# Hybrid decoder trunk on 8 cores: another DRAM layout of x and the output, and another order of groups, taps and memory squares

## The diff under test

The host lays out x and the output so that a pair of chunks is contiguous in DRAM (512 KB); before, each partition had a row of 16 KB of all eight chunks, of which a pair took 4 KB. All four pairs of the first tile are issued on the queue of SyncE; before, ScalarE's queue took two of them. Each of the first two weight chunks waits for two pairs of the first tile; before, the first waited for nothing and the second for all four. At a layer's start the query and key groups stand ahead of the value groups and wait for one normalised chunk at a time. In the attention slots taps are taken ahead of block pieces, the squares of the memory come two slots later and their total one slot later.

```diff
--- before.py
+++ after.py
@@ -190,8 +190,8 @@
             for t in range(NT):
                 if l == 0 and t == NT - 1:
                     conv_first(8, 0, 8)
-                groups = [("v", (s, l, hh, t), base + W_V + hh) for hh in range(4)]
-                groups += [("qk", (s, l, 0, which, t), base + W_QK + which) for which in range(2)]
+                groups = [("qk", (s, l, 0, which, t), base + W_QK + which) for which in range(2)]
+                groups += [("v", (s, l, hh, t), base + W_V + hh) for hh in range(4)]
                 for n, (kind, key, c) in enumerate(groups):
                     if first and t + 1 < NT:
                         if n == 0:
@@ -246,7 +246,7 @@
 
             def background(slot, free):
 
-                for work in (blocks, taps, turns):
+                for work in (taps, blocks, turns):
                     while work and work[0][0] <= slot and work[0][1] <= free + 0.3:
                         _, cost, item = work.popleft()
                         p.add(*item)
@@ -302,9 +302,9 @@
                     block_end(slot, u + 1)
                 if slot and fill[slot - 1][0] == "conv_u":
                     p.add("tap", fill[slot - 1][1])
-                if n_conv <= slot < n_conv + 4:
-                    p.add("mem_squares", s, l, slot - n_conv)
-                if slot == n_conv + 6:
+                if n_conv + 2 <= slot < n_conv + 6:
+                    p.add("mem_squares", s, l, slot - n_conv - 2)
+                if slot == n_conv + 7:
                     p.rows += 1
                     p.add("mem_total", s, l, 7, p.rows % 2)
                 if slot >= n_conv + 8:
@@ -501,13 +501,13 @@
 
 def build_program():
     nc = bass.Bass("TRN2", target_bir_lowering=False, dynamic_dma_scratch_size=8192)
-    xT = nc.dram_tensor("xT", [NSEQ, NT, 128, KC, TC], F32, kind="ExternalInput").ap()
+    xT = nc.dram_tensor("xT", [NSEQ, NT, KC // 2, 128, 2, TC], F32, kind="ExternalInput").ap()
     memT = nc.dram_tensor("memT", [NSEQ, 128, KC, MEM], F32, kind="ExternalInput").ap()
     pos = nc.dram_tensor("pos", [NSEQ, SEQ], I32, kind="ExternalInput").ap()
     wst = nc.dram_tensor("wst", [DEPTH * NCH, 128, KC, 128], F32, kind="ExternalInput").ap()
     consts = nc.dram_tensor("consts", [128, NCONST], F32, kind="ExternalInput").ap()
     lamg = nc.dram_tensor("lamg", [1, DEPTH * LAMG], F32, kind="ExternalInput").ap()
-    outT = nc.dram_tensor("outT", [NSEQ, NT, 128, KC, TC], F32, kind="ExternalOutput").ap()
+    outT = nc.dram_tensor("outT", [NSEQ, NT, KC // 2, 128, 2, TC], F32, kind="ExternalOutput").ap()
 
     with ExitStack() as st:
         sb = lambda n, s, d: st.enter_context(nc.sbuf_tensor(n, s, d))
@@ -584,7 +584,7 @@
         cols = lambda t: slice(t * TC, t * TC + TC)
         hcol = lambda k, t: hT[:, t * KC + k, :]
         hpair = lambda j, t: hT[:, t * KC + 2 * j:t * KC + 2 * j + 2, :]
-        xpair = lambda s, j, t: xT[s, t, :, 2 * j:2 * j + 2, :]
+        xpair = lambda s, j, t: xT[s, t, j]
         gain = lambda c, k: cst[:, c + k:c + k + 1]
         O3 = Ost[:, 0:1032].rearrange("p (n c) -> p n c", c=129)
         pair = lambda t, n: t.rearrange("p (c q) -> p c q", c=2)[:, :, 0:n]
@@ -620,7 +620,7 @@
             for kind, *a in items:
                 if kind == "setup":
                     for t in range(NT):
-                        for j in range(t == 0, KC // 2, 1 + (t == 0)):
+                        for j in range(KC // 2):
                             q.dma_start(out=hpair(j, t), in_=xpair(0, j, t)).then_inc(*h_in[t][j].at(0))
                         if t == 0:
                             q.dma_start(out=cst[:], in_=consts[:, :]).then_inc(*c_in.at("cst"))
@@ -660,7 +660,7 @@
                     (s, l, what, t), k = a[0], a[1]
                     if k % 2:
                         w.wait_ge(*xn.of((a[0], k)))
-                        q.dma_start(out=outT[s, t, :, k - 1:k + 1, :], in_=hpair(k // 2, t)).then_inc(*out_by[t][k // 2].at(s))
+                        q.dma_start(out=outT[s, t, k // 2], in_=hpair(k // 2, t)).then_inc(*out_by[t][k // 2].at(s))
                     if k == KC - 1 and s + 1 < NSEQ:
                         for j in range(KC // 2):
                             w.wait_ge(*out_by[t][j].of(s))
@@ -684,9 +684,8 @@
             for g in range(n_chunk):
                 free_after.setdefault(plan.freed_at[g], []).append(g + NSLOT)
             for g in range(NSLOT):
-                if g == 1:
-                    for j in range(KC // 2):
-                        w.wait_ge(*h_in[0][j].of(0))
+                if g < 2:
+                    w.wait_ge(*h_in[0][2 * g + 1].of(0))
                 if g == 6:
                     w.wait_ge(*h_in[2][KC // 2 - 1].of(0))
                 weights(g)
@@ -744,11 +743,13 @@
                     if last:
                         grp.value[("chunk", g)] = grp.count
 
-            def dense(kind, key, b, chunk, rhs, event):
+            def dense(kind, key, b, chunk, rhs, event, made=None):
 
                 out = bank(b, event, (kind, key))
                 wt = weights(chunk[0])
                 for k in range(KC):
+                    if made:
+                        w.wait_ge(*made(k))
                     mm = t_.matmul(out, lhsT=wt[:, k, :], rhs=rhs(k), start=(k == 0), stop=(k == KC - 1))
                 used(mm, (kind, key), chunk)
 
@@ -775,7 +776,7 @@
                     used(mm, ("v", key), chunk)
                 elif kind == "qk":
                     key, b, chunk = a
-                    dense(kind, key, b, chunk, lambda k: bX[:, k, cols(key[4])], copied)
+                    dense(kind, key, b, chunk, lambda k: bX[:, k, cols(key[4])], copied, lambda k: xn.of(((key[0], key[1], "mix", key[4]), k)))
                 elif kind in ("conv_h", "conv_u", "conv_c"):
                     key, b, chunk = a
                     dense(kind, key, b, chunk, lambda k: bX[:, k, cols(key[3])], copied if kind == "conv_h" else mult)
@@ -939,8 +940,6 @@
 
             for kind, *a in items:
                 if kind == "setup":
-                    for j in range(0, KC // 2, 2):
-                        a_.dma_start(out=hpair(j, 0), in_=xpair(0, j, 0)).then_inc(*h_in[0][j].at(0))
                     w.wait_ge(*setup.of("matrices"))
                 elif kind == "lambda":
                     w.wait_ge(*setup.of("dots"))
@@ -1377,7 +1376,7 @@
     in_maps = []
     for c in range(8):
         xs = x[2 * c:2 * c + 2]
-        xTc = np.ascontiguousarray(xs.reshape(NSEQ, NT, TC, KC, 128).transpose(0, 1, 4, 3, 2))
+        xTc = np.ascontiguousarray(xs.reshape(NSEQ, NT, TC, KC // 2, 2, 128).transpose(0, 1, 3, 5, 4, 2))
         ms = mem[2 * c:2 * c + 2]
         mTc = np.ascontiguousarray(ms.transpose(0, 2, 1).reshape(NSEQ, KC, 128, MEM).transpose(0, 2, 1, 3))
         in_maps.append(dict(xT=xTc, memT=mTc, pos=np.ascontiguousarray(positions[2 * c:2 * c + 2]),
@@ -1385,6 +1384,6 @@
     res = run_bass_kernel_spmd(nc, in_maps, core_ids=list(range(8)))
     out = np.empty((16, SEQ, D), np.float32)
     for c in range(8):
-        o = np.asarray(res.results[c]["outT"]).reshape(NSEQ, NT, 128, KC, TC)
-        out[2 * c:2 * c + 2] = o.transpose(0, 1, 4, 3, 2).reshape(NSEQ, SEQ, D)
+        o = np.asarray(res.results[c]["outT"]).reshape(NSEQ, NT, KC // 2, 128, 2, TC)
+        out[2 * c:2 * c + 2] = o.transpose(0, 1, 5, 2, 4, 3).reshape(NSEQ, SEQ, D)
     return out
```

## The computation

```python
for l in range(2):                                  # D=1024, SEQ=2048, MEM=256, per sequence
    xn = rms_norm(h, norm_mix_g[l])
    proj = xn @ w_in[l]                             # 4 heads of q, k (2x64 each), v (128); gates b, c and hc (512 each)
    q, k = rotary(q), rotary(k)
    p = causal_softmax(q @ k.T / 8)                 # two maps per head
    o = rms_norm((p[0] - lam * p[1]) @ v, subln_g) * (1 - lambda_init)
    u = c_gate * hc                                 # conv_h, conv_u
    y = b_gate * (w0 * u[t-2] + w1 * u[t-1] + w2 * u[t])   # conv_c, tap, taps
    h = h + concat(o, y) @ w_mix_out[l]
    kv = rms_norm(mem, mem_norm_g) @ w_xkv[l]       # mem_squares, mem_total, mem_normal
    h = h + cross_attention(rms_norm(h), kv, w_xq[l], w_xo[l])
    h = h + square(relu(rms_norm(h) @ w_ff1[l])) @ w_ff2[l]
out = rms_norm(h, final_g)
```

## Where the time went without the edit

| | |
|---|---|
| time, two executions | 3984.93 and 4505.83 us (median 4245.38) |
| profiled execution | 3850.94 us, span 3849.8 us |
| cores' spans | 3842.9 to 3849.8 us, clock 0.998 to 0.999 |
| TensorE matmuls | 3785.8 us busy (98%), 23008 |
| VectorE | 1965.0 us busy (51%) |
| ScalarE | 1588.4 us busy (41%) |
| GpSimd | 468.8 us busy (12%) |
| DMA | 196.24 MB, mean 51 GB/s |

### One profiled run, no edit

The page is one execution under the profiler, slowest core; times in us unless marked ns, Lnnn a source line. Parts: engine busy times, 40 slices in busy tenths (PEclk is TensorE's granted clock), DMA queues, the critical chain, the costliest instruction groups (busy, mean ns, idle before and its releaser), DMA issues.

```text
span 3849.8 us, 64502 instructions; the slowest of 8 cores (3842.9 to 3849.8 us)
## 1 busy us (share of the span) xinstructions
PE 3785.8 (98%) x23008; PEld 1903.2 (49%) x23008; DVE 1965.0 (51%) x3959; ACT 1588.4 (41%) x2398; POOL 468.8 (12%) x873
## 2 busy tenths in 40 slices
PE   7999999999999999999999999999999999999998
PEld 5555444444655544444465554444446555444444
DVE  5665454344466455443566645534354664553435
ACT  5774441113476454111457645311134764531113
POOL 1222000000022200001012220000101222000000
PEclk9999999999999999999999999999999999999999
DMA  6226312223122621323441271122311127112222
GB/s 142 32 29 95 60 14 39 39 39 47 23 33 42 103 36 20 62 39 51 103 127 31 44 103 33 23 39 39 59 19 32 26 48 107 23 28 39 39 44 88
DMA packets 128787, 196.24 MB, mean 51 GB/s; under 512 B 45152, under 2 KB 49760, under 8 KB 128480
## 3 DMA queue, kind: packets, MB, share of 16 engines
q0 software_dynamic: 78336, 142.64, 24.8%
q1 hardware_dynamic: 49856, 48.43, 4.6%
q10 hardware_dynamic: 288, 1.05, 0.1%
HBM read 309.51 MB, written 16.78 MB: 85 GB/s over the span
## 4 chain that ended last, share of the span: by engine, by line
PE 94%; DVE 2%; DMA 2%; issue 1%; ACT 1%; POOL 0%; DVEq 0%; ACTq 0%; POOLq 0%; SPq 0%
PE pp L752 59%; PE pp L812 7%; PE pp L895 6%; PE pp L876 6%; PE pp L917 6%; PE pp L791 3%; PE pp L773 3%; PE pp L763 2%; PE pp L838 1%; PE pp L861 1%; PE pp L848 1%; PE pp L883 1%; DMA wb<-wst 1%; DMA bX<-memT 0%; DMA hT<-xT 0%
## 5 line engine op out<-in xcount | busy, mean ns | idle before, releaser
L752 PE MATMUL pp<-bX,wb 128*128 128x512 bf16 x6656 | 1482.4, 379 | 12.2 <-DVE bC L1212 6.4
L752 PEld LDWEIGHTS pp<-bX,wb 128*128 128x128 bf16 x6656 | 639.2, 98 | 751.2 <-issue 27.3
L1272 DVE TENSOR_TENSOR hT<-pp,hT 128x512 f32<-128x512 f32 x768 | 526.2, 690 | 721.5 <-PE pp L752 579.2
L1114 ACT ACTIVATE E<-pp 128x512 f32<-128x512 f32 x512 | 305.4, 597 | 1228.4 <-PE pp L752 1224.7
L752 PE MATMUL pp<-bA,wb 128*128 128x512 bf16 x3584 | 798.0, 380 | 11.2 <-DVE bC L1212 7.8
L1297 DVE TENSOR_TENSOR bA<-E 128x512 bf16<-128x512 f32 x512 | 353.6, 692 | 491.8 <-ACT E L1114 491.5
L1044 ACT ACTIVATE E<-pp 128x1024 bf16<-128x1024 f32 (+1 forms) x576 | 530.7, 974 | 173.3 <-PE pp L791 172.8
L679 POOL DMA_DIRECT2D wb<-wst x512 | 274.1, 537 | 2636.7 <-PE pp L752 1878.9
L752 PEld LDWEIGHTS pp<-bA,wb 128*128 128x128 bf16 x3584 | 348.2, 98 | 421.0 <-issue 14.4
L812 PEld LDWEIGHTS pp<-bV,E 128*128 128x128 bf16 x4352 | 272.3, 98 | 165.5 <-issue 100.2
L812 PE MATMUL pp<-bV,E 128*128 128x129 bf16 x4352 | 341.6, 222 | 4.1 <-DVE bC L1212 2.6
(11 more groups left out here) (104 smaller groups left out, 2383.1 us busy)
## 6 DMA issues: line engine op xcount, KB each, us to landing
wb<-wst POOLq DMA_DIRECT2D x512, 256.0 KB, 4.1
outT<-hT SPq DMA_DIRECT2D x32, 512.0 KB, 3.2
hT<-xT SPq DMA_DIRECT2D x30, 512.0 KB, 8.8
bC<-wst POOLq DMA_DIRECT2D x32, 256.0 KB, 10.6
bX<-memT SPq DMA_DIRECT2D x4, 1024.0 KB, 9.1
bV<-xT SPq DMA_DIRECT2D x4, 512.0 KB, 8.8
hT<-xT ACTq DMA_DIRECT2D x2, 512.0 KB, 9.9
bA<-obw SPq DMA_TRANSPOSE x64, 2.4
```

Source lines behind the costliest of these rows:

```text
L752: mm = t_.matmul(out, lhsT=wt[:, k, :], rhs=rhs(k), start=(k == 0), stop=(k == KC - 1))
L1114: a_.activation(out=relu(j), in_=ps[b], func=AF.Relu).then_inc(*copied.at((kind, key)))
L1272: v.tensor_tensor(out=hcol(ci, t), in0=ps[b], in1=hcol(ci, t), op=ALU.add).then_inc(*added.at((kind, key)))
```

## Measured

Run time went up by 1.6%.

The changed kernel takes 3916.1 us (median of 11 executions), the kernel before 3853.61 us (median of 10). The ratio is 1.0158, with a 95% interval of 1.0145 to 1.017: slower by 1.6%, about 60 us. In some executions of either kernel one die runs at a lower clock and takes far longer; the ratio leaves them out, and the two executions shown ahead of the prediction were of that kind. The profiled execution has a span of 3906.9 us, all cores between 3900.9 and 3906.9, at a mean granted clock of 0.989 to 0.991 instead of 0.998 to 0.999.

The account below looks back on a forecast made before the run. The prediction took TensorE, busy for 98% of the span, as the bound. From 3850.9 us it took 2 us at the start and 6 us in the attention stages, giving 3843 us, range 3826 to 4120.

Parts of the forecast that it names:

- TensorE bounds the kernel, only its idle time can move the end: Whole span: TensorE is busy for 98%, so only shortening its idle time, some 64 us in all, can move the end.
- Taps ahead of blocks take about 6 us of the 14.1 us wait for the convolution's product: Four attention stages: fewer block pieces between taps and gated product should take about 6 us off TensorE's 14.1 us wait.
- One 2.7 us wait for a transposed block may come back longer: Attention stages: a possible cost of putting taps ahead of blocks, given no size beyond the 2.7 us.
- The case against the forecast: Weights reach TensorE about 10 us later at the start, delayed blocks cost 2 us in four stages: 3869 us, within 2%.
- The later memory squares run on ScalarE, which is no bound there: Attention stages: moving the memory's squares later was given no term, as ScalarE is no bound there.
- The new layout of the stores can change only the last microseconds: End of the kernel: the stores' new layout can change only the last microseconds; no term in the sum.
- 2 us of gain at the start: Kernel start: queries and keys first, chunk by chunk, and squares perhaps sooner, against later weights; 2 us gain, an estimate.
- The sum, 8 us of gain: Whole kernel: 2 us at the start and 6 us in the attention stages, from 3850.9 to 3843 us.
- The range: Predicted time, 3826 to 4120 us, stretched upward because two earlier timed executions, 3984.93 and 4505.83 us, lay above the profiled 3850.94.

## Review

### Why the prediction was wrong

**The main cause.** Putting the taps of the convolution ahead of the pieces of finished attention blocks in VectorE's work delays the last head's blocks of the first two tiles, with which the output projection begins. That alone took the kernel before from about 3850 to 3913 us (ratio 1.0191, 1.0115 to 1.0268), and with block pieces first again and all else of the change kept, the changed kernel took 3841 us (ratio 0.9976 to the kernel before). In the changed kernel TensorE waits for transposed blocks eight times, two in each of the four attention stages, 56.2 us in sum where it waited 2.7, and on top of that its granted clock drops to the lower level behind each of these waits.

**How the order does it.** The list of items is shared by all engines, and a slot has a budget of VectorE time. A finished block goes through four pieces (the join of its two maps, its squares, GpSimd's root, the weighing) and a transpose by DMA. In the last slots of the convolution taps are due beside block pieces. Once they go first they spend the budget, and the pieces of the last head's first block slip slot by slot, as the two lists of items show: before, its weighing stood ahead of the last two gate products of the convolution; after, it stands behind both and right ahead of the first projection. The second block's squares, root and weighing stand together right ahead of the projection of its tile. An exponential of ScalarE (1.02 us), GpSimd's masks behind it, the root (1.01), the weighing (1.15) and the transpose (2.41) follow one another with TensorE idle for 7.20 us. The root's input was ready at 315.54 us and the root began at 317.32: on GpSimd it stood behind masks of newer scores, so some 1.8 us of this wait come from GpSimd's order and not from VectorE. With taps first only until eight slots before the projection the loss was gone (ratio 1.0004), so it's these last slots and no general lateness of VectorE.

**Why the first wait is as long as the second.** The first late block only lacks weighing and transpose, 1.14 and some 2.4 us. But its transpose is issued from the same queue right behind the memory's load of 1 MB, and lands in 6.69 us, with the DMA engines full and all compute engines idle from 300 to 305 us. With the load issued behind it instead, it landed in 2.93 us on core 4, the wait was 3.91 us instead of 7.7, and the eight waits summed to 43 to 46 us instead of 54 to 56. The Trainium skill, "DMA: Bandwidth & Descriptors", section "Queues, rings and completion order", says that a DMA's semaphore increment lands only after every earlier write of its SDMA engine; the trace agrees, with 6.69 us behind the load and 2.93 ahead of it. Whether this rule or the full engines alone (share 1.07) held the transpose up, no run tells.

**The clock.** Of 57.1 us more span between the slowest cores, 46.3 are more waiting and some 11 are left. On core 1, whose record is whole, the split is 43.1 us of waits and 15.6 us of slower matmuls in 58.2. In the first stage the four first matmuls of a projection took 1.87 us instead of 1.03 behind both waits, of 7.67 and 7.20 us, and the granted clock of the stretch was 0.50. The mean clock over the run fell from 0.998 to 0.989 on the slowest core. The lower clock was not wholly new: in the kernel before, eight matmuls at the same place took 1.49 and 1.91 us behind a wait of 1.85. The Trainium skill, "TensorE: Matmul & The Clock Gate", section "HAM oscillation", describes this pattern of a kernel that waits for DMA and resumes at half clock; the rows agree, with 0.50 behind the wait of 7.67 us.

**The steps one by one.**
- "TensorE bounds the kernel, only its idle time can move the end": right for gains. It hid that the idle time can grow: the 57 us are newly made idle time and lower clock. The granted clock has no term in the forecast.
- "Taps ahead of blocks take about 6 us of the 14.1 us wait for the convolution's product": the mechanism held, and the size was low; the wait fell by 8.6 us, to 5.5.
- "One 2.7 us wait for a transposed block may come back longer": this is the step that failed. It named the right wait, and left it out of the sum. It became eight waits and 56.2 us. The case against the forecast put it at 2 us in each of four stages, 8 us in all, where 13 to 15 us came in each: two blocks are late per stage, and it had neither the serial chain through GpSimd, nor the transpose's collision with the load, nor the clock. Its other part, weights that come 10 us late at the start, did not come about: the first scores began at 90.3 to 95.6 us on the eight cores, before at 92.2 to 96.2.
- "The later memory squares run on ScalarE, which is no bound there": nearly so. Before, TensorE waited 0.7 to 3.0 us for exponentials on seven of the eight cores; with the squares later and block pieces first such a wait is left on one core, 1.5 us. That the later squares did this is likely but was not tested alone.
- "The new layout of the stores can change only the last microseconds": nothing against it, and no gain there. From the end of the last matmul to the end of the span it is 9.73 us before and 9.74 after.
- "2 us of gain at the start": not shown. The first scores began at 92.2 to 96.2 us before, at 90.3 to 95.6 in the changed kernel and at 89.5 to 93.6 in it with block pieces first; but with the old start and only the taps moved they began at 91.2 to 93.4. Two executions of the same start differ by nearly as much as the gain that was forecast.
- The sum, 8 us of gain, is by luck near what the change brings without its new order of taps, about 9: 6 of the 8 were to come from that very order, which this run doesn't have. There the listed waits sum to 40.7 to 46.9 us on the eight cores instead of 49.4 to 51.7; which part of the change saved them wasn't tested. With the new order the change loses 60, and the forecast had the wrong sign.
- The range was stretched up to 4120 us only because the two timed executions lay above the profiled one. That it holds 3916 owes nothing to the reasoning about the change.

### What to carry to other kernels

When one list sets the order on all engines, a new priority between two kinds of background work must be followed to the point where the work that was put back has its deadline: here a reading of the items around the first output projection would have shown the weighing of the block two items ahead of its reader. A wait that nearly vanishes in the old profile (2.7 us) may have no slack behind it, and its cost when it opens is the whole serial chain over each engine and DMA in it, with what stands ahead of each step on its engine, and the lower clock after it. Keep small transfers that something waits for ahead of a large load on their queue.

### What the runs showed of the hardware

- Transposes of 128 KB that were issued just behind a load of 1 MB landed in 5.09 to 6.69 us (the four stages of the changed kernel's slowest core) and once in 7.67; issued ahead of it in 2.77 to 2.93 (core 4), and with no load near in 2.39 to 2.42.
- After an idle time of about 7 us of TensorE the granted clock was 0.50 (1.2 GHz). Shorter waits cost clock too, but less and not each time: after 3.91 us the first four matmuls took 1.86 us, after 3.53 to 3.61 us (the other three stages of that core) 1.02 and the next four 1.45 to 1.69, and after 1.85 us in the kernel before (core 2) 1.49 and the next four 1.91 in the first stage, but 1.02 in the third.
- With the new start TensorE stood still for 1.1 to 4.7 us near 50 us on every core, with no releaser shown ("issue"); before, three of eight cores had such a gap, of 1.5 to 2.3 us. What it waits for stays open.
